# Order of ScalarE's row norms and transposed-tile evacuations at the start of a hybrid decoder step on eight cores

**Profile.** One profiled execution on the slowest core, in us unless ns is written; L12 is line 12 of the kernel. 1 busy time (PEld: TensorE's weight loads), 2 busy tenths in 40 slices (PEclk: granted clock), 3 DMA queues, 4 the chain that ended last, 5 costly groups with the idle time before them and its releaser, 6 DMA issues.

```text
span 3196.1 us, 51290 instructions; the slowest of 8 cores (3154.5 to 3196.1 us)
## 1 busy us (share of the span) xinstructions
PE 3023.5 (95%) x18555; PEld 1532.5 (48%) x18555; DVE 1387.0 (43%) x2122; ACT 968.3 (30%) x1532; POOL 89.7 (3%) x143
## 2 busy tenths in 40 slices
PE   4899999889999999799999988899999999999998
PEld 2444444345444555454545445445555454545443
DVE  2457776354210454486786824422222222222333
ACT  5557874122311444212222344311111111111111
POOL 0000000000000000001000000000000000000000
PEclk9789999999999999899999998999999999999999
DMA  8545336975568453565333337511313122126553
GB/s 225 145 154 146 130 129 139 224 194 172 175 140 151 139 144 108 87 124 71 70 53 61 60 84 198 143 39 38 62 37 62 37 56 44 39 60 114 201 204 141
DMA packets 167780, 367.46 MB, mean 115 GB/s; under 512 B 79964, under 2 KB 115708, under 8 KB 148396
## 3 DMA queue, kind: packets, MB, share of 16 engines
q1 hardware_dynamic: 115024, 238.85, 24.0%
q0 software_dynamic: 49744, 108.24, 21.2%
q10 hardware_dynamic: 2768, 17.10, 1.3%
HBM read 398.19 MB, written 121.63 MB: 163 GB/s over the span
## 4 chain that ended last, share of the span: by engine, by line
PE 84%; ACT 5%; DMA 4%; issue 3%; DVE 3%; SPq 0%; DVEq 0%; ACTq 0%; POOLq 0%
PE bank L2570 21%; PE bank L1748 11%; PE bank L1253 7%; PE bank L2576 7%; PE bank L2713 7%; PE bank L1028 5%; PE bank L443 4%; PE bank L1039 3%; PE bank L565 3%; PE bank L1020 2%; PE bank L1022 1%; PE bank L2197 1%; ACT hTo L597 1%; DMA actA<-xs 1%; PE bank L433 1%
## 5 line engine op out<-in xcount | busy, mean ns | idle before, releaser
L1748 PE MATMUL bank<-hTo,ringB 128*128 128x512 bf16 x1920 | 438.5, 383 | 13.5 <-DVE t2s L1900 7.3
L2606 DVE TENSOR_TENSOR mg<-bank,sg 128x512 f32<-128x512 f32 (+2 forms) x240 | 140.6, 586 | 635.7 <-PE bank L2576 593.5
L2589 ACT ACTIVATE sg<-bank 128x512 f32<-128x512 f32 (+2 forms) x240 | 123.2, 513 | 761.5 <-PE bank L2570 761.5
L2570 PE MATMUL bank<-hTo,ringB 128*128 128x512 bf16 (+1 forms) x1536 | 328.6, 367 | 9.7 <-issue 9.7
L2570 PE MATMUL bank<-hTo,ringA 128*128 128x512 bf16 (+1 forms) x1536 | 326.7, 366 | 0.0
L1748 PEld LDWEIGHTS bank<-hTo,ringB 128*128 128x128 bf16 x1920 | 186.9, 99 | 232.3 <-issue 23.4
L2570 PEld LDWEIGHTS bank<-hTo,ringB 128*128 128x128 bf16 x1536 | 150.5, 98 | 171.3 <-issue 12.7
L2570 PEld LDWEIGHTS bank<-hTo,ringA 128*128 128x128 bf16 x1536 | 149.9, 98 | 159.8
L443 PE MATMUL bank<-khr,hTo 128*128 128x512 bf16 x768 | 194.8, 398 | 17.2 <-DVE G L695 9.0
L565 PE MATMUL bank<-ringA,hTo 128*128 128x512 bf16 x768 | 183.4, 394 | 0.1
L1900 DVE TENSOR_TENSOR t2s<-bank,actA 64x512 f32<-64x512 f32 x192 | 132.2, 689 | 6.0
(11 more groups left out here) (437 smaller groups left out, 4300.1 us busy)
## 6 DMA issues: line engine op xcount, KB each, us to landing
actA<-xs SPq DMA_DIRECT2D x80, 1024.0 KB, 5.9
s_s<-c SPq DMA_DIRECT2D x72, 512.0 KB, 7.5
Zs<-wx SPq DMA_DIRECT2D x69, 256.0 KB, 4.1
ringB<-w POOLq DMA_DIRECT2D x32, 512.0 KB, 5.8
y_own<-actA ACTq DMA_DIRECT2D x15, 1024.0 KB, 4.3
ringB<-wgm POOLq DMA_DIRECT2D x8, 1536.0 KB, 10.3
ringA<-wgm POOLq DMA_DIRECT2D x8, 1536.0 KB, 10.7
HB<-hTo SPq DMA_DIRECT2D x16, 512.0 KB, 7.9
```

Of the source, the lines that this page charges most:

```text
L1748: m_ = te.matmul(b_main[x.gi % 3][:, :], lhsT=wch[:, n % 4, c, :], rhs=hTo[:, x.tb, c, :], start=c == 0, stop=c == NCH - 1)
L2570: m_ = te.matmul(bank[n % 4][:, 0:N], lhsT=wgt[k][:, br, c, :], rhs=rhs, start=c == 0, stop=c == NCH - 1)
L2589: sg_ok.up(se.activation(out=sg[n % 3][:, 0:N], in_=bank[n % 4][:, 0:N], func=AF.Sigmoid))
L2606: d = br_ok.up(ve.tensor_tensor(out=dst[:, 0:N], in0=bank[4 + n % 4][:, 0:N], in1=sg[n % 3][:, 0:N], op=ALU.mult))
```

**Starting point.**

| quantity | value |
|---|---|
| time, median of 3 runs (range) | 3181.72 us (3172.97 to 3474.06) |
| profiled execution, its own time | 3197.71 us |
| its span, core 3, the slowest | 3196.1 us (cores: 3154.5 to 3196.1) |
| busy: TensorE, VectorE, ScalarE | 95%, 43%, 30% |
| TensorE's share of the chain that ended last | 84% |
| core 3, 42.3 to 61.3 us: TensorE, ScalarE busy | 18.0 us, 17.2 us of 19.0 |
| core 3, 78.3 to 150 us: TensorE busy, granted clock | 58.9 of 71.7 us, 0.80 |
| 16 transposes of a tile (L433), first tiles, later | 1.89 us, 1.07 us |
| 16 key matmuls of tile 0 (L565), later tiles | 4.34 us, 3.61 us |
| evacuation of a tile (L612), a copy of a piece (L691) | 1.9 us, 0.64 us |
| TensorE's wait for the norm of memory rows, rounds 5, 6, 7 | 2.8, 2.9, 2.3 us |

**Task.**

```python
h = _rmsnorm(x, g_norm)
z = h @ w_in
log_a = jax.nn.log_sigmoid((ga @ w_alpha2 + b_alpha).astype(jnp.float32)) / GLA_TAU
# _gla, per chunk
b_end = b[:, :, -1:, :]
S_new = jnp.exp(b_end[:, :, 0, :])[..., None] * S + jnp.einsum('bhsk,bhsv->bhkv', ki * jnp.exp(b_end - b), vi)
```

**Patch.** Ahead of round 0 ScalarE does only the norm of tile 0, then evacuates tile 0. In round 0 TensorE does the decay input, the keys and the suffix sum of tile 0 and then the transposes of tile 1; ScalarE does the decay of tile 0, then the norm of tile 1, the evacuation of tile 1 and the norm of tile 2. In rounds 1 to 7 the norm that a round holds is that of the tile two ahead; round 7 holds two norms, and from round 8 on they are three ahead as before. VectorE's program is not touched.

```diff
--- before.py
+++ after.py
@@ -542,7 +542,7 @@
                         m_ = te.matmul(b_ga[q:q + 32, 0:128], lhsT=wga[:, c, :], rhs=hTr[:, n % 3, c, :], start=c < 4,
                                        stop=c >= NCH - 4)
                     p_gm.up(m_)
-                    if n + 1 < NP:
+                    if n and n + 1 < NP:
                         prior_transposes(n + 1)
                     mem_tensor(n)
                     pieces_now = range(4 * (n - GRP), 4 * (n - GRP) + 4) if n >= GRP else ()
@@ -568,6 +568,8 @@
                     te.wait_ge(p_la.sem, p_la.b + n + 1)
                     p_sf.up(te.matmul(b_sf[:, :], lhsT=LmB, rhs=lar[:, n % 2, :], start=n == 0, stop=True,
                                       skip_group_check=True))
+                    if n == 0:
+                        prior_transposes(1)
                     for P in pieces_now[2:4]:
                         prior_piece(P)
 
@@ -613,8 +615,7 @@
                                           in_=tp[half][:, :].rearrange("p (c t) -> p c t", c=8), func=AF.Copy))
 
             def prior_scalar():
-                for n in range(3):
-                    prior_norm(n)
+                prior_norm(0)
                 prior_evacuate(0)
                 for n in range(NP):
                     se.wait_ge(p_gm.sem, p_gm.b + n + 1)
@@ -633,12 +634,18 @@
                     if n >= 2:
                         se.wait_ge(p_tr.sem, p_tr.b + n - 1)
                     p_la.up(se.activation(out=lar[:, n % 2, :], in_=tEr[:], func=AF.Ln, bias=one_col))
-                    if n + 3 < NP:
+                    if 1 <= n <= 7:
+                        prior_norm(n + 2)
+                    if 7 <= n < NP - 3:
                         prior_norm(n + 3)
                     se.wait_ge(p_sf.sem, p_sf.b + n + 1)
                     if n >= 2:
                         se.wait_ge(p_kh.sem, p_kh.b + n - 1)
                     p_dk.up(se.activation(out=dkr[:, n % 2, :], in_=b_sf[:], func=AF.Exp, scale=-1.0 / 16))
+                    if n == 0:
+                        prior_norm(1)
+                        prior_evacuate(1)
+                        prior_norm(2)
                     if MEM_T - 1 <= n < MEM_T + 2:
                         mem_norm(n - MEM_T + 1)
                     if TAB0 <= n < TAB0 + 4 * NTAB and (n - TAB0) % 4 == 3:
```

**Effect.** Run time went up by 0.88%.

The changed kernel takes 3210.27 us (median of 4 runs, 3206.43 to 3210.88), the kernel before 3177.34 us in the same comparison. The ratio is 1.0088, 95% interval 1.0069 to 1.0107: 0.9% slower, 22 to 34 us. The ratio compares fast executions alone, leaves out one of the kernel before at 3474.06 us in which the cores of a die had a lower clock, and so is not the quotient of the two medians. The profiled execution took 3206.43 us, its longest span is 3204.9 us (core 5). The median of the single cores' spans, over the executions compared, is 3196.2 us. In two later sessions the kernel before had 3170.7 and 3174.0 us by that measure and the changed kernel, run again in the second, 3196.4 us.

The account below looks back on a forecast made before the run. ScalarE was taken to bound the stage until round 4, TensorE from then on. Losses of 5, 7.5 and 15.5 us less 8 us taken back gave +20 at most; less 2 for overlap, 3200 us, range 3184 to 3213.

Parts of the forecast that it names:

- The sum of 20 us: Whole stage: the losses of three closed chains add to +20 us at the most, and nothing behind the stage returns it.
- three terms of 5, 7.5 and 7.5 us: Losses up to round 1's Exp, in rounds 1 to 3 with the entry of round 4, and in rounds 4 to 7.
- The start: Round 0: tile 1's norm waits for tile 0's suffix sum, so for its late key weights; 5 us lost.
- its 57: Round 1's Exp near 57 us instead of 52.12, after norm, scaling, transposes, evacuation and the norm of tile 2.
- the anchor: Round 1's decay Exp at 52.12 us before the change, the time from which the 5 us loss was counted.
- Rounds 1 to 4: Rounds 1 to 3 turn serial; two rounds and the entry of round 4 lose 7.5 us.
- The serial round: Rounds 1 to 3: norm, scaling, transposes, evacuation, Exp and Ln follow one another, 9.1 us a round, not 6.4.
- Rounds 4 to 8: Rounds 4 to 7: 15.5 us of waits for copies, of which 8 us are taken back.
- The wait for the copy: Rounds 4 to 7: VectorE scales tile n+2 ahead of copying two pieces, so the third piece waits 3.9 us each round.
- 8 us of this would be taken back: Rounds 5 to 7: the waits for the memory rows' norm give back 8 us of the 15.5 us.
- The 2 us that the forecast took off for overlap: Whole stage: an allowance of 2 us for overlap, set against the sum of +20 us.
- The rival: Granted clock, 0.80 between 78.3 and 150 us, rises with TensorE's gaps, returning up to 12 us: 3180 us; no separate chance.

Follow-up runs that it names:

- both edits: The changed kernel with tile 1's norm right behind tile 0's decay Ln and, in rounds 4 to 7, VectorE's two copies ahead of the scaling: ratio 1.0021.

**Why the prediction was right, and where it was short.**

The forecast was slower by about 18 us, 3200 us in a range of 3184 to 3213; the kernel became slower by 22 to 34 us, 3210 us. The direction and the mechanism held. The sum of 20 us was called an upper bound, and it was not one: at the start of round 8, 21.8 to 27.9 us are lost on the eight cores, median 27.2. On core 3, whose rows the forecast read, its three terms of 5, 7.5 and 7.5 us measured 6.2, 8.6 and 6.9; on the median core 9.2, 9.1 and 9.5. A round is counted here from the start of one decay Exp on ScalarE to the next.

**The main cause.** The change takes away the slack between ScalarE's norms and the engines that need them, in the first eight rounds. Norm, scaling, transposes, evacuation, Exp and Ln then follow one another, and 27.9 us are lost on core 0 by round 8, with none after it up to round 12. With the norms' distance changed alone, and the old start kept, 20.3 us of loss appear on core 0 by round 8 (14.7 to 20.3 on the eight cores); with the new start alone, on the four cores whose loads came in time, 10.2 to 12.3 by round 4. Core by core, the two together come to the loss of the change within 4 us.

**The start: 5 us forecast, 6.2 on the profiled core, 9.7 and 9.4 on cores 0 and 4.** The forecast said that the norm of tile 1 would wait for tile 0's keys, and these for weights that land at 35.5 us, and put that norm at 41.4 us. It came at 41.72, and with that one norm moved ahead of the wait, round 1 came 8.0 us earlier: the mechanism is right. That the two times agree to 0.3 us is in part luck, as three errors offset one another: the keys started 0.6 us earlier (34.94), took 1.6 us longer (5.98, not 4.34), and suffix sum and decay took some 0.7 us less. The parts it named behind the norm, up to the norm of tile 2, add up to 53 and not to its 57; the trace has the end of that norm at 52.7, and behind it the scaling, transposes and evacuation of tile 2, which the forecast did not name, up to the Exp at 58.37.

The largest miss is the anchor. The forecast took its 52.12 us from the slowest core of the profile before, where the norm of tile 1 could start only at 33.16 us; on core 0 it started at 27.72, and on the seven other cores round 1's Exp stood at 49.3 to 50.9 us. The slowest core was late partly there, and so hid part of what the others would lose. The second is TensorE's speed. The transposes of round 1 took 1.86 us on core 3, where they took 1.07 before, and ran at a granted clock of 0.50. That the keys, too, ran at the lower level behind 10.5 us of idleness is likely from their length and not shown: the record reads 1.00 there, as it does in the kernel before at 42.3 us, where 16 transposes took 1.89 us.

The granted clock of rounds 0 and 1 on core 0, after and before (stretch, length, busy us with counts by engine, then PEclk, DMA share, GB/s):

```profile
42.00:50.00 8.00, 1.87 (x16) 1.63 (x16) 2.35 (x1) 4.00 (x7) 0.00 (x0) 0.80 0.18 28
50.00:58.00 8.00, 2.46 (x33) 2.22 (x34) 2.95 (x2) 4.25 (x7) 0.00 (x0) 0.50 0.59 186
```

```profile
42.00:50.00 8.00, 8.00 (x61) 3.84 (x60) 2.95 (x2) 7.34 (x12) 0.00 (x0) 1.00 0.45 168
50.00:58.00 8.00, 6.96 (x57) 3.39 (x56) 2.95 (x2) 7.60 (x12) 0.00 (x0) 1.00 0.83 280
```

TensorE is busy 4.3 us of these 16 and the grant falls to 0.50, which is 1.2 GHz of 2.4; in the kernel before it is busy 15 us of the same 16 and keeps 1.00. The Trainium skill, "TensorE: Matmul & The Clock Gate", section "What's actually happening", says that activity releases the throttle and idleness brings the half rate back; by that rule, the trace agrees. A forecast that opens gaps in TensorE's work has to price what follows the gap at the lower level.

**Rounds 1 to 4: 7.5 us forecast, 9.5 measured** (89.6 - 59.1 = 30.5 us against 70.4 - 49.4 = 21.0). The serial round, forecast 9.1 us, took 9.6, 9.4 and, into round 4, 11.5, where about 10 was forecast. Of the 9.6, 0.5 us lie between scaling and evacuation, priced at 0.6 us and measured 1.1. On core 6 of the changed kernel that last one took 13.0, and its transposes 1.86 us and 7 of the first 8 matmuls of the pieces 3.19 at the lower level; core 3 needed 10.1. So the entry of round 4 varies by 3 us, and the slower matmuls account for most of it. Over the eight cores rounds 1 to 4 took 29.6 to 32.1 us.

**Rounds 4 to 8: 7.5 us forecast, 8.7 measured** (77.8 against 69.1 us). The wait for the copy was 3.7 us three times and 3.1 once on core 0, forecast 3.9 each. That 8 us of this would be taken back by shorter waits for the memory rows' norm was right: these waits are 8.6 us in the kernel before and nothing in the changed one. With the copies put ahead of the scaling, the waits for the copy went and 5.0 us of the others came back, so that only 8.5 us of time were won on core 0 and 7.1 at the median. The waits alone would leave 14.3 - 8.6 = 5.7 us; what adds to this is in part what follows a wait: the two pieces behind it took 2.52, 3.52, 3.57 and 3.10 us, against 1.89 in the full clock, while the kernel before has two such slow pairs (3.49 and 3.57).

**The 2 us that the forecast took off for overlap** had no row behind them. The three stretches lie one behind the other, so what they lose adds without any overlap: 9.7 + 9.5 + 8.7 = 27.9 on core 0. A few microseconds may come back later: in five of the six kernels run afterwards the median core's span is 3 to 6 us less behind than its round 12. Nothing was tried there, and why stays open.

**The rival**, a clock that rises with the gaps and pays for them, did not carry. In the gaps themselves the clock fell. Behind them, between 145 and 300 us, cores 2 and 3 of the profile before ran at 0.85 and after at 0.98 and 0.99. Core 3, before and then after:

```profile
145.00:300.00 155.00, 151.41 (x965) 71.17 (x963) 94.69 (x125) 97.37 (x146) 2.70 (x5) 0.85 0.57 159
```

```profile
145.00:300.00 155.00, 145.36 (x1025) 71.37 (x1024) 101.00 (x131) 103.22 (x154) 3.23 (x6) 0.99 0.62 167
```

Core 3 came out 12.7 us faster (3183.4 against 3196.1), core 2 only 16.3 us slower. The six others already ran at 1.00 in that stretch, had nothing to win there, and came out 25.5 to 40.4 us slower. Whether the gaps gave cores 2 and 3 their clock back is not shown: with the norms' distance changed alone, which has gaps too, cores 6 and 7 ran at 0.92 between 170 and 300 us and the others at 1.00.

**Where the time hides part of the loss.** With the norms' distance changed alone round 8 came 20.3 us late on core 0 and 16.1 at the median, the median core's span was 14 us longer, and the slowest core, which is the metric, 0.1% (-0.2 to +0.4%). So most of the step from 20 to 14 us is core 0 against the median, and what the metric hides is the rest. In the kernel before, a pair of cores ran from about 140 to 300 us at a lower granted clock than the others and set its time: the cores' spans lie between 3154.5 us at 0.983 and 3196.1 us at 0.972. What puts a pair of cores there in one execution and not in another was not tried, and stays open.

**What to carry to other kernels.**

A distance between a producer and its consumer (norms three tiles ahead) is what keeps engines in parallel; before shortening it, add up one trip round the ring of engines and compare it with the round. Moving work into an idle stretch gains nothing if what now stands behind it is released later, so look for the last thing that each moved instruction waits for, and for the instructions that it in turn holds up in its own engine's order. Take the anchor of a forecast, and the result of an experiment, from several cores: the slowest one may be slow for a reason that the change removes or covers, and one core alone may be the best case. "The engines are independent processors", as the Trainium skill has it ("Trainium Architecture — The Big Picture", section "What this means for kernel authors"), but each reads its own list in order: the four waits of TensorE, 14.3 us in all on core 0, came from two neighbours on VectorE's list, and swapping these brought 8.5 us back there (7.1 at the median of eight cores).

**What the runs showed of the hardware that was not expected.**

With the norms three ahead again after the late start, one 1 MB load of a tile took 30.4 us on core 0, next to 2 MB of weights on another queue, another tile's load and stores; the 16 DMA engines were busy 87% or more of every 5 us from 70 to 100 us. On core 4 the load of the same tile took 15.6 us and its norm waited 0.37 us. The Trainium skill, "DMA: Bandwidth & Descriptors", section "Issuing engines are not separate DMA queues", says that transfers begun by different engines share the same 16 DMA engines and interleave; that the tile's load was slow because of this sharing fits, but the same weights were on their way on core 4 too, and no run here took them away to show it.

A lower clock took pairs of cores and not a whole die: between 150 and 200 us core 3 of the kernel before was granted 0.81 and core 0, of the same four, 1.00. The pair was cores 2 and 3 there and with both edits (0.93), and cores 6 and 7 with the norms' distance changed alone (0.92) and with the copies first (0.90), from 170 to 300 us, with 1.00 on the six others each time.
